# Value scratch by pair and partition, and earlier and later loads around stick-breaking

**Profiler page.** How to read it: one execution, slowest core, us unless ns; L and a number is a source line. 1 busy time by engine, 2 the same in 40 slices (tenths; PEclk the granted TensorE clock), 3 DMA queues, 4 the chain that set the end, 5 groups by cost and what they waited for, 6 DMA issues and landing times. The chain is left out here.

```text
span 855.6 us, 12952 instructions; the slowest of 8 cores (837.2 to 855.6 us)
## 1 busy us (share of the span) xinstructions
PE 727.3 (85%) x4002; PEld 615.3 (72%) x4002; DVE 495.5 (58%) x771; ACT 355.5 (42%) x591; POOL 256.7 (30%) x193
## 2 busy tenths in 40 slices
PE   0857999999999999995688779997857989999992
PEld 0535878788788878874477658886746979999991
DVE  4473477847766783624689776775464463333326
ACT  3104543521342252123377345665543535555530
POOL 0003352310140131010445421354075673334420
PEclk9976999999999999997899898999987989999997
DMA  8995556876696681888969998530584545666401
GB/s 264 312 332 171 173 154 200 303 202 187 216 263 182 185 266 62 222 311 226 254 204 266 258 276 315 198 100 1 147 295 149 156 159 166 180 184 189 149 1 49
DMA packets 79154, 169.61 MB, mean 198 GB/s; under 512 B 4176, under 2 KB 44016, under 8 KB 75888
## 3 DMA queue, kind: packets, MB, share of 16 engines
q1 hardware_dynamic: 79088, 168.79, 65.1%
HBM read 129.71 MB, written 39.06 MB: 197 GB/s over the span
## 5 line engine op out<-in xcount | busy, mean ns | idle before, releaser
L1806 POOL TENSOR_TENSOR f_up_l<-f_up_raw,r_kv 128x2048 fp32r<-128x2048 f32 x16 | 75.9, 4746 | 108.8 <-ACT r_kv L1760 108.8
L1875 DVE TENSOR_TENSOR f_a_l<-f_act,f_a_h 128x256 fp32r<-128x256 f32 x32 | 29.5, 923 | 84.0 <-ACT f_a_h L1794 83.8
L107 PE MATMUL f_ps_u<-r_wk,r_kv 128*128 128x256 f32 x256 | 72.9, 285 | 0.1
L108 PE MATMUL f_ps_u<-r_wk,f_up_l 128*128 128x256 f32 x256 | 72.8, 284 | 0.0
L109 PE MATMUL f_ps_u<-r_wk,r_kv 128*128 128x256 f32 x256 | 72.7, 284 | 0.0
L1837 DVE TENSOR_TENSOR f_down_l<-r_down_raw,f_down_h 128x2048 fp32r<-128x2048 f32 x18 | 44.6, 2480 | 41.2 <-ACT f_down_h L1765 41.2
L107 PE MATMUL f_ps_d<-f_down_h,f_a_h 128*128 128x512 f32 x128 | 51.3, 401 | 4.6 <-DVE f_a_l L1875 4.6
L1765 ACT ACTIVATE f_down_h<-r_down_raw 128x2048 fp32r<-128x2048 f32 x20 | 38.1, 1911 | 33.9 <-PE f_ps_d L109 33.9
L107 PE MATMUL a_ps<-a_h_h,a_wk_h 128*128 128x512 f32 x128 | 49.9, 390 | 1.7 <-PEq L83 1.7
L108 PE MATMUL f_ps_d<-f_down_h,f_a_l 128*128 128x512 f32 x128 | 51.1, 399 | 0.0
L107 PEld LDWEIGHTS f_ps_u<-r_wk,r_kv 128*128 128x128 f32 x256 | 49.6, 194 | 1.6 <-issue 0.5
(11 more groups left out here) (330 smaller groups left out, 2029.3 us busy)
## 6 DMA issues: line engine op xcount, KB each, us to landing
a_raw<-ada_later SPq DMA_DIRECT2D x32, 512.0 KB, 5.0
v_scratch<-k_vals SPq DMA_DIRECT2D x32, 512.0 KB, 4.6
l_vpair<-v_scratch SPq DMA_DIRECT2D x8, 2048.0 KB, 14.3
f_up_raw<-w_up SPq DMA_DIRECT2D x16, 1024.0 KB, 7.0
r_down_raw<-w_down SPq DMA_DIRECT2D x16, 1024.0 KB, 6.1
k_scratch<-k_keys SPq DMA_DIRECT2D x28, 512.0 KB, 4.4
b_ada<-ada_first SPq DMA_DIRECT2D x8, 1024.0 KB, 16.5
a_x<-x SPq DMA_DIRECT2D x16, 512.0 KB, 9.1
```

The lines of the kernel that those rows point to most:

```text
L107: pe.matmul(out, wh, xh, start=first, stop=False)
L108: pe.matmul(out, wl, xh, start=False, stop=False)
L1806: nc.gpsimd.tensor_tensor(up_l[:, i % SLOTS, :, :], up_raw[:, i % SLOTS, :, :], up_h[:, i % SLOTS, :, :].bitcast(F32), ALU.subtract).then_ ...
L1875: nc.vector.tensor_tensor(a_l[:, f % 3, :], act2[:, f % 2, :], a_h[:, f % 3, :].bitcast(F32), ALU.subtract).then_inc(al_made, 1)
```

**Starting point.**

| | us |
|---|---|
| time, median of 3 runs (lowest to highest) | 856.8 (855.29 to 858.24) |
| the profiled execution: its own time | 857.14 |
| the profiled execution: span of the slowest core (core 1) | 855.6 |
| spans of the 8 cores | 837.2 to 855.6 |
| busy: PE, VectorE (DVE), ScalarE (ACT), GpSimd (POOL) | 727.3, 495.5, 355.5, 256.7 |

**Task.**

```python
x = layer_norm(x, ln_in_g, ln_in_b)
h = x * (1.0 + scale1) + shift1
proj = h @ w_in[l]
sb_q, sb_k, sb_v, c_q, c_kv, k_rope = jnp.split(proj, split_at, axis=-1)
q_all = rms_norm(c_q, q_norm_g[l]) @ w_uq[l]          # latent queries, rotary part turned by apply_rope
kv = rms_norm(c_kv, kv_norm_g[l]) @ w_ukv[l]          # latent keys (64 columns a head) and values (64 a head)
# stick-breaking, 8 heads: strictly causal
z = einsum('bqhd,bkhd->bhqk', q_blk, k_pre) * SB_HEAD_DIM ** -0.5
log_keep = where(strict, log_sigmoid(-z), 0.0)
log_later = cumsum(log_keep, axis=3, reverse=True) - log_keep
w = where(strict, exp(log_sigmoid(z) + log_later), 0.0)
sb_out = einsum('bhqk,bkhd->bqhd', w, v_pre)
# latent attention, 8 heads: softmax over nope + rotary scores with a block-causal chunk mask
mix = concatenate([sb_y, mla_y], axis=-1) @ w_o[l]
x = layer_norm(ALPHA * x + (1.0 + gate1) * mix, ln1_g, ln1_b)
h2 = x * (1.0 + scale2) + shift2
ff = square(relu(h2 @ w_up[l])) @ w_down[l]
x = layer_norm(ALPHA * x + (1.0 + gate2) * ff, ln2_g, ln2_b)
```

**Patch.** The scratch of the values is laid out by pair of heads, partition, block of 128 keys and column, where it was by side, token and column. A pair is read with 16 KB in a row per partition where it was 1 KB per partition and block; a store writes 1 KB in a row per pair and partition where it was 4 KB per token. The pair tiles lie over tiles of the key stage (pair 0 over `x`, pair 1 behind `h_f`), and the first two heads' queries have a tile of their own over `h_f`. In the last key group, 12 of 16 blocks of pair 0 are loaded at the group's start and the other 4 ahead of the store of job `LATE + 6`; the first queries are loaded at job `LATE + 1`; the mask passes through `raw` and is loaded behind the keys of heads 0 and 1 and the last modulation. Pair 1 is no longer issued behind the wait for all jobs. Of the latent queries six heads, and the first two pieces of `w_o`, are loaded in the latent stage. The diff, cut:

```diff
-def load_pair_values(eng, W, R, L, pair):
-
-    side, at = pair // 4, pair % 4
-    source = W["v"][side][:, at * 2 * P:(at + 1) * 2 * P].rearrange("(b p) n -> p b n", p=P)
-    eng.dma_start(L["vpair"][:, pair % VALUE_RING, :, :].bitcast(F32), source).then_inc(R["v_loaded"][pair % VALUE_RING], 16)
...
+def load_pair_values(eng, W, R, pair, blocks=slice(0, TILES)):
+
+    source = W["v"][pair][:, blocks, :]
+    eng.dma_start(R["vpair"][pair % VALUE_RING][:, blocks, :].bitcast(F32), source).then_inc(R["v_loaded"][pair % VALUE_RING], 16)
+
+
+def values_arrived(pair):
+
+    return 16 * (pair // VALUE_RING + 1 + (pair % VALUE_RING == 0))
+
+
+def load_queries(eng, W, to, heads, loaded):
...
-        eng.dma_start(R["hq"][half * HD:(half + 1) * HD, heads, :].bitcast(F32), W["q"][heads].rearrange("h p t -> p h t")).then_inc(loaded, 16)
+        eng.dma_start(to[half * HD:(half + 1) * HD, :, :].bitcast(F32), W["q"][heads].rearrange("h p t -> p h t")).then_inc(loaded, 16)
...
-        mask_raw = x[:, 0, 0:TG + 3 * P]
+        mask_raw = A["raw"][:, 0, 0:TG + 3 * P]
...
-                sp.dma_start(W["v"][side][g * TG + t * P:g * TG + (t + 1) * P, :].rearrange("p (h n) -> p h n", h=HEADS), value_place(g, j).bitcast(F32)).then_inc(vals_stored[r % 2], 16)
+                sp.dma_start(W["v"][4 * side:4 * side + 4, :, 4 * g + t, :].rearrange("a p n -> p a n"), value_place(g, j).bitcast(F32).rearrange("p (a b) n -> p a (b n)", b=2)).then_inc(vals_stored[r % 2], 16)
...
+                if g == NG - 1:
+                    for i in range(2):
+                        sp.wait_ge(vals_stored[i], 16 * (g * 4))
+                    load_pair_values(sp, W, R, 0, slice(0, 4 * g))
...
-                    sp.dma_start(mask_raw, T["sb_mask"]).then_inc(mask_loaded, 16)
                     for i in range(2):
                         sp.wait_ge(keys_stored[i], 16 * (g * 4 + 2))
-                    for h in range(KEY_RING):
+                    for h in range(2):
+                        load_head_keys(sp, W, R, h)
+                    sp.wait_ge(ada_used, ADA)
+                    sp.dma_start(mask_raw, T["sb_mask"]).then_inc(mask_loaded, 16)
+                    for h in range(2, KEY_RING):
                         load_head_keys(sp, W, R, h)
...
-                    if g == NG - 1 and j == LATE + 4:
-                        load_queries(sp, W, R, slice(0, 2), R["first_q_loaded"])
+                    if g == NG - 1 and j == LATE + 1:
+                        sp.wait_ge(turn_low, read(g, READS))
+                        load_queries(sp, W, R["first_q"], slice(0, 2), R["first_q_loaded"])
+                    if g == NG - 1 and j == LATE + 6:
+                        for i in range(2):
+                            sp.wait_ge(vals_stored[i], FIRST_VALUES[i])
+                        load_pair_values(sp, W, R, 0, slice(4 * g, TILES))
...
-                load_pair_values(sp, W, R, L, pair)
-
-            for i in range(2):
-                sp.wait_ge(K["vals_stored"][i], K["first_values"][i])
-            load_values(0)
-            load_queries(sp, W, R, slice(2, HEADS), R["q_loaded"])
+                load_pair_values(sp, W, R, pair)
+
+            load_queries(sp, W, sq[:, 2:HEADS, :], slice(2, HEADS), R["q_loaded"])
+            load_values(1)
             sp.wait_ge(K["job_done"], K["jobs"])
-            load_values(1)
...
-            for half in range(2):
-                sp.dma_start(L["mq"][half * HD:(half + 1) * HD, :, :].bitcast(F32), W["q"][HEADS:2 * HEADS].rearrange("h p t -> p h t")).then_inc(l_loaded, 16)
+            load_queries(sp, W, L["mq"][:, 0:2, :], slice(HEADS, HEADS + 2), l_loaded)
             load_values(3)
...
-            for i in range(2):
-                sp.dma_start(F["down_raw"][:, i, :, :], output_rows(T, i)).then_inc(wo_loaded, 16)
...
+                queries = (R["first_q"] if h < 2 else sq)[:, h, :]
                 if kind == X:
                     for part in range(2):
-                        pe.matmul(out, sq[:, h, part * OWN:part * OWN + P], keys[:, TG:2 * TG], start=part == 0, stop=False, skip_group_check=True)
+                        pe.matmul(out, queries[:, part * OWN:part * OWN + P], keys[:, TG:2 * TG], start=part == 0, stop=False, skip_group_check=True)
...
-                    return L["vpair"][:, h // 2 % VALUE_RING, block, (h % 2) * P:(h % 2 + 1) * P]
+                    return R["vpair"][h // 2 % VALUE_RING][:, block, (h % 2) * P:(h % 2 + 1) * P]
...
+            load_queries(sp, W, mq[:, 2:HEADS, :], slice(HEADS + 2, 2 * HEADS), mq_loaded)
...
+                if pair == 2:
+                    for i in range(2):
+                        sp.dma_start(F["down_raw"][:, i, :, :], output_rows(T, i)).then_inc(wo_loaded, 16)
+            sp.wait_ge(wo_loaded, 32)
...
+                    if k == 2:
+                        pe.wait_ge(mq_loaded, 32)
...
-        "v": nc.dram_tensor("v_scratch", (2, SEQ, HEADS * P), F32).ap(),
+        "v": nc.dram_tensor("v_scratch", (HEADS, P, TILES, 2 * P), F32).ap(),
...
+            x_at = nc.sbuf_base
...
+            vpair = [nc.alloc_sbuf_tensor_at(f"vpair{i}", [P, TILES, 2 * P], F32R, offset=at) for i, at in enumerate((x_at, h_f_at + 4 * OWN * HEADS))]
+            R["vpair"] = vpair
+            R["first_q"] = nc.alloc_sbuf_tensor_at("first_q", [P, 2, 2 * OWN], F32R, offset=h_f_at)
...
-            L = {"mq": l.sb("mq", [P, HEADS, 2 * OWN], F32R), "mq_r": l.sb("mq_r", [P, HEADS, OWN], F32R), "krot": l.sb("krot", [P, SEQ], F32R), "vpair": l.sb("vpair", [P, VALUE_RING, TILES, 2 * P], F32R)}
+            L = {"mq_r": l.sb("mq_r", [P, HEADS, OWN], F32R)}
+            l.sb("vpair1_place", [P, TILES, 2 * P], F32R)
+            L["mq"], L["krot"] = l.sb("mq", [P, HEADS, 2 * OWN], F32R), l.sb("krot", [P, SEQ], F32R)
```

More of the change, by code:

```diff
@@ L543, in load_head_keys @@
     eng.dma_start(head_keys(R, h).bitcast(F32), W["k"][h]).then_inc(R["k_loaded"][h % KEY_RING], 16)
-def load_pair_values(eng, W, R, L, pair):
-    side, at = pair // 4, pair % 4
-    source = W["v"][side][:, at * 2 * P:(at + 1) * 2 * P].rearrange("(b p) n -> p b n", p=P)
-    eng.dma_start(L["vpair"][:, pair % VALUE_RING, :, :].bitcast(F32), source).then_inc(R["v_loaded"][pair % VALUE_RING], 16)
-def load_queries(eng, W, R, heads, loaded):
+def load_pair_values(eng, W, R, pair, blocks=slice(0, TILES)):
[4 more added lines that the diff above has]
+def load_queries(eng, W, to, heads, loaded):
     for half in range(2):
-        eng.dma_start(R["hq"][half * HD:(half + 1) * HD, heads, :].bitcast(F32), W["q"][heads].rearrange("h p t -> p h t")).then_inc(loaded, 16)
+        eng.dma_start(to[half * HD:(half + 1) * HD, :, :].bitcast(F32), W["q"][heads].rearrange("h p t -> p h t")).then_inc(loaded, 16)
 def phase_keys(nc, T, W, R, A, r, shared):
@@ L683, in low_of @@
             return h_l[:, k, :] if k < KD else lat_l[:, k - KD, :]
+        last_value = value_slot(NG - 1, SBV + 3)
+        FIRST_VALUES = [16 * sum(v % 2 == i for v in range(last_value + 1)) for i in range(2)]
         @block.sync
@@ L1055, in _ @@
                     mm.then_inc(job_done, 1)
-        last_value = value_slot(NG - 1, SBV + 3)
         return {
@@ L1061, in phase_keys @@
             "keys_stored": keys_stored, "vals_stored": vals_stored, "rot_stored": rot_stored, "stores": 16 * NG * 4, "rot_stores": 16 * NG,
-            "first_values": [16 * sum(v % 2 == i for v in range(last_value + 1)) for i in range(2)],
         }
@@ L1108, in phase_stick_breaking @@
         y_low_made, y_sum_made, y_made = s.sem("y_low_made"), s.sem("y_sum_made"), s.sem("y_made")
-        wo_loaded, tables_made = s.sem("wo_loaded"), s.sem("tables_made")
+        tables_made = s.sem("tables_made")
         block = s.block()
@@ L1277, in scores @@
                 keys = head_keys(R, h)
+                queries = (R["first_q"] if h < 2 else sq)[:, h, :]
                 if kind == X:
                     for part in range(2):
-                        pe.matmul(out, sq[:, h, part * OWN:part * OWN + P], keys[:, TG:2 * TG], start=part == 0, stop=False, skip_group_check=True)
+                        pe.matmul(out, queries[:, part * OWN:part * OWN + P], keys[:, TG:2 * TG], start=part == 0, stop=False, skip_group_check=True)
                     for part in range(2):
                         at = part * OWN + P
-                        pe.matmul(out[0:HALF, :], sq[:, h, at:at + HALF], keys[:, 3 * TG:4 * TG], start=part == 0, stop=False, skip_group_check=True)
+                        pe.matmul(out[0:HALF, :], queries[:, at:at + HALF], keys[:, 3 * TG:4 * TG], start=part == 0, stop=False, skip_group_check=True)
                     masked(out, CROSS).then_inc(z_done, 1)
@@ L1288, in scores @@
                     at = part * OWN + tile * P
-                    mm = pe.matmul(out, sq[:, h, at:at + P], keys[:, j * TG:(j + 1) * TG], start=part == 0, stop=part == 1 and kind in (0, 1), skip_group_check=True)
```

(30 more changed lines are left out.)

**Predicted.** Transfers, not PE, were taken to bound the passage from the key stage to stick-breaking; 4.8 + 3.6 + 5.0 + 2.0 - 4 made about 11 us won, so 846 us, 838 to 857 in 8 of 10 cases.

**After the run.** The kernel now needs 0.67% less time.

The kernel after takes 851.93 us against 857.92 us (medians of 15 runs each); the ratio is 0.9933, with a 95% interval of 0.9906 to 0.9959, so it is faster by about 5.7 us (3.5 to 8.1). Forecast were 846 us and about 11 us. (In the profiled executions of two of the kernels further down, loads_alone and keys_behind, two cores of one die had a lower clock; their stretches are medians over the four cores of the other die.)

The account below looks back on a forecast made before the run.

Parts of the forecast that it names:

- Faster, and by waits for transfers: From key stage to stick-breaking, PE's transfer waits shrink, for about 11 us won; chance of faster 0.80.
- The late waits: In stick-breaking, PE's waits of 5.0 us for a value pair and 2.0 us for the other queries go.
- What made them go: Pair 1 no longer held behind the last job; latent queries and output weights leave a stretch with DMA share 1.05.
- 4.8 us for the first scores: At stick-breaking's start, ScalarE's 4.79 us without scores are won, out of PE's 9.0 us wait for first queries.
- 3.6 us for the first pair: In stick-breaking, PE's 3.6 us wait for a value pair goes, since three quarters of pair 0 arrive during the last key group.
- the 4 us for a longer drain: At the key stage's end, stores in 1 KB pieces lengthen the drain; 4 us taken off as an estimate.
- the last store still gates the pipeline behind it: At the key stage's end, the last value store still holds up what follows; no size given.
- Slower, by stores that take twice the time in all four groups: In the key stage, a 10.59 us store wait repeats per group, about 30 us lost, so 867 us; chance of slower 0.12.

Follow-up runs that it names:

- loads_alone: The kernel after with the old layout of the value scratch (4 KB stores, 1 KB reads) and the loads at their new places; ratio 0.9906 to the kernel before.
- keys_behind: The kernel after with 2 MB of keys (heads 2 and 3) issued behind the key stage's last stores instead of ahead; ratio 0.9957 to the kernel before.

**Why the prediction was half right.**

**Faster, and by waits for transfers: right, at half the size.** About 11 us (846 us) were forecast; 5.7 us (3.5 to 8.1) were measured, a ratio of 0.9933.

**The late waits, 5.0 us for a pair of values and 2.0 us for queries: the sum right, in part by luck.** The stretch from the first product with the values to the latent attention went from 82.1 to 75.2 us (medians of the 8 cores). The two numbers were those of the slowest core; in the median the late pair's wait was only 3.0 us and the queries' 0.9 us. What was won lies around these two waits all the same: 2.5 us in the first head's product (10.6 to 8.1 us) and 4.5 us in the sixth and seventh heads' (13.2 to 10.0 and 10.8 to 9.5), while the four heads between them kept their times within 0.1 us. So by these medians each wait cost some 1.5 us more than its own length. In the 12 us from the first product the cores ran 75 to 83 matmuls instead of 45 to 66, at a granted clock of 0.87 to 1.00 instead of 0.72 to 0.86; how much of this is readiness of the units and how much clock was not taken apart.

**What made them go: partly misread.** Both the larger reads and the relief of the queue by loads moved to the latent attention were thought to matter. With the layout alone the time was that of the kernel before (1.0011), though the late pair's wait fell from 3.0 to 0.75 us; with the loads moved and the old layout it was 0.9906 and no such wait was left; with layout and early loads, but the latent queries and output weights loaded in stick-breaking again, 0.9919. So the loads' earlier places are what both gaining kernels share. The early loads with neither of the other two parts were not run, so whether they suffice quite alone is open.

**The step that failed: 4.8 us for the first scores and 3.6 us for the first pair, priced as a gain of 8.4 us, or 4.4 us with the 4 us for a longer drain taken off.** From the last evacuation of the key stage to the first product only 2.7 us were won (18.7 to 16.0), and the last evacuation came 2.7 us later, so that up to the first product nothing was won (273.3 us from the first evacuation before, 274.2 after). That is the 5.3 us which the measured gain lacks. ScalarE did start its sigmoids without the idle 4.79 us, but GpSimd clears a tile that overlies the value tiles of the key stage and so waits for the last store of values to land, and ScalarE's next sigmoids are held until then too. That landing came no earlier but later, 44.0 us after the first evacuation of the last group instead of 41.0, and GpSimd's wait for it, 0.6 us in the median before, became 5.7 us. The first product now starts 4.7 us behind it, and 4.1 to 4.9 us in every other kernel that loads early and keeps the tile there. The prediction named this gate ("the last store still gates the pipeline behind it") and gave it no price.

The main cause of the missing half is thus that the waits taken away had hidden another, for the last store of values, which stands in the same queue behind the loads that were moved forward. With the tile at a place of its own and both waits for that store lifted, the stretch from the last evacuation to the first product fell to 12.1 us, 6.6 us below that of before, where 8.4 had been forecast. The kernel still gained nothing clear by it (0.9911, beside 0.9933), because the queries of the later heads, which go through the same queue behind the same stores, then came 2.9 us late. With the first queries loaded ahead of the last group's stores instead of among them, the last store landed at 41.7 us and the ratio was 0.9854 (0.9812 to 0.9897). In these runs the head of stick-breaking is bound by the order and the bytes of one queue; the waits that PE shows there are not terms that can be added.

**4 us taken off for stores in pieces of 1 KB: a cost of 2.7 us appeared, for another reason.** The key stage's evacuations took 258.0 us instead of 255.3. Most of this lies in the last group, from its first to its last evacuation: 33.0 us instead of 30.8, and 30.4 with the layout alone, so the pieces do not make it. With the old layout and the moved loads it was 32.8 us, and 32.2 and 31.4 in the kernels with the tile freed and with the latent loads back, which have the same transfers there. So it goes with the loads that now stand in the queue ahead of the last stores or among them. With 0.5 MB of queries taken out from among them the last group took 30.0 us, with 2 MB of keys taken out 29.7. The cores of one execution differ by 3 to 7 us in this stretch, so the sign is better shown than the sizes; and the mask, which was moved among the keys and which ScalarE now waits for, was not moved back alone, so its share stays open.

Transfers of one queue are seen to wait for what was issued ahead of them. The issues of 365 to 385 us on the slowest cores, by line with their number, size and median time to landing, show it, before and then after, where the first two stores of the last group stand behind 4 MB of keys (2 MB shown) and, after, the mask:

```profile
r_kv<-k_scratch SPq DMA_DIRECT2D x2, 1024.0 KB, 14.0
v_scratch<-k_vals SPq DMA_DIRECT2D x2, 512.0 KB, 14.6
```

```profile
r_kv<-k_scratch SPq DMA_DIRECT2D x2, 1024.0 KB, 14.9
v_scratch<-k_vals SPq DMA_DIRECT2D x2, 512.0 KB, 18.1
```

The Trainium skill, in "DMA: Bandwidth & Descriptors", section "Queues, rings and completion order", says that on each DMA engine the descriptors of a queue are taken in order. The trace agrees: in the groups ahead the same 512 KB stores land in 4.0 us before and 4.7 us after, and with 2 MB of the keys issued later the first store of the last group lands in 9.4 us instead of 16.9 (medians of four cores).

**Slower, by stores that take twice the time in all four groups, at 867 us: did not come.** In the groups ahead the stores of 1 KB pieces landed in 4.7 us after against 4.0 us before (medians of 24, on the slowest core of each), and PE waited there as little as before (5.1 to 6.7 us in all between 130 and 330 us, 4.7 to 6.6 before).

**What to carry to other kernels.**

Before a wait is priced as a gain, look for what else gates the same next step and is hidden only because the wait is longer; a tile laid over an older one gives such a gate, and it shows in the profile as a short or zero wait of an engine that nobody watches. Where several waits at one passage are fed by one queue, sum the bytes ahead of the last transfer that is needed, not the waits. A load that is moved earlier belongs ahead of the stores whose landing frees tiles, not among them: 0.5 MB of queries placed so made this kernel faster (0.9854 beside 0.9933).

**What the hardware showed that was not expected.**

Four times as many rows per store, and rows sixteen times as long per load, left the time unchanged (1.0011, 0.9973 to 1.0049, with the layout alone): there the 512 KB stores took 4.3 instead of 4.0 us in the first three groups and the 2 MB loads of pairs 12.0 instead of 14.3 us, in the median on the slowest core of each, and the time followed neither.
